# All five engine queues reordered call by call, and the last gate product split by columns, in a hybrid attention, pooling and FFN block

### What is the reference?

```python
def reference(x, p, ...):                       # x: (1, 1024, 1024) float32
    h = x
    a = rmsnorm(h, ln_mix); z = a @ w_in
    q, k, v, g_out, g_lr, u = split(z)          # 256, 256, 512, 512, 16, 512 columns
    gk = log_sigmoid(g_lr @ w_gate_lr + b_gate) / 16
    o = gla_chunked(q, k, v, gk)                # S_t = exp(gk_t) S_{t-1} + k_t v_t ; o_t = q_t S_t, 4 heads
    o = rmsnorm(o, gla_norm) * silu(g_out)
    y_pool = multiscale_pool(u, w_pool, pool_scale)   # trailing means of 2, 4, 8, 16 rows
    h = h + concat(o, y_pool) @ w_out
    f = rmsnorm(h, ln_ffn)
    h = h + (silu(f @ w_ffn_gate) * (f @ w_ffn_up)) @ w_ffn_down      # 1024 -> 2816 -> 1024
    e = rmsnorm(h, ln_ple)
    h = h + sigmoid(e @ w_ple_gate) * (p @ w_ple_proj)
    return rmsnorm(h, ln_final)
```

### What was edited?

The order of the calls in the queues of SyncE, ScalarE, VectorE and TensorE is rewritten over the whole kernel; the FFN loop is written out call by call. At the start the second half of the key weights is loaded ahead of `h`; ScalarE squares `h` before it casts tile 1, and VectorE makes all eight low parts of the key weights and the variance of the core's own rows before the low part of tile 0. The warming products go from 10 to 8. At the end the second column half of the gate product is made as two quarters of 256 columns in banks of their own, the sigmoid's table is loaded ahead of the root, the last square runs on VectorE, and the output is scaled and stored as 640 columns (VectorE) and 384 (ScalarE).

```diff
-WARM = 10
+WARM = 8
...
+        TAIL = [slice(0, HALF), slice(HALF, HALF + FB), slice(HALF + FB, D)]
+        TAIL_GATE = [pb[4][:], pb[5][:, 0:FB], pb[1][:, 0:FB]]
+        TAIL_EMBEDDING = [pb[2][:], pb[3][:, 0:FB], pb[3][:, FB:2 * FB]]
...
             key_weights(0)
             tile_t(0)
             sp.dma_start(small[:, N_GAIN:N_SMALL], dr["small"][:, N_GAIN:N_SMALL]).then_inc(small_landed, 16)
+            sp.dma_start(w_gl[RANK:RANK + 1, :], dr["b_gate"]).then_inc(gate_w_landed, 16)
+            key_weights(1)
             sp.dma_start(h[:], dr["x_k"][0]).then_inc(own_landed, 16)
-            key_weights(1)
             tile_t(1)
             tile_k(1)
+            sp.dma_start(w_gl[0:RANK, :], dr["w_gate_lr"][0]).then_inc(gate_w_landed, 16)
             piece("q")
-            sp.dma_start(w_gl[RANK:RANK + 1, :], dr["b_gate"]).then_inc(gate_w_landed, 16)
-            sp.dma_start(w_gl[0:RANK, :], dr["w_gate_lr"][0]).then_inc(gate_w_landed, 16)
-            sp.dma_start(suffix_raw[:], dr["suffix"]).then_inc(suffix_landed, 16)
             tile_t(2)
             sp.dma_start(xh_raw[:], dr["x_ht"].rearrange("p (k n) -> p k n", k=KT)).then_inc(xh_landed, 16)
             tile_k(2)
+            tile_t(3)
             sp.dma_start(c_sums_raw[:], dr["sums"]).then_inc(sums_landed, 16)
-            tile_t(3)
-            sp.dma_start(win_own[:], dr["win_own"]).then_inc(win_landed, 16)
+            piece("u0")
             tile_k(3)
-            piece("u0")
+            sp.dma_start(suffix_raw[:], dr["suffix"]).then_inc(suffix_landed, 16)
             piece("u1")
             sp.dma_start(c_masks[:], dr["masks"].rearrange("p (l i) -> p l i", l=NL)).then_inc(masks_landed, 16)
+            sp.dma_start(x_halo[:], dr["x_h"]).then_inc(x_halo_landed, 16)
+            sp.dma_start(p_raw[:], dr["p_t"]).then_inc(p_landed, 16)
             tile_t(4)
-            sp.dma_start(gn_row[:], dr["gla_norm"].broadcast_to([P, DV])).then_inc(row_landed, 16)
+            sp.dma_start(win_own[:], dr["win_own"]).then_inc(win_landed, 16)
+            tile_k(4)
+            sp.dma_start(w_pl[:], dr["w_pool"][0].rearrange("g c d -> c g d")).then_inc(win_landed, 16)
             sp.dma_start(win_halo[:], dr["win_halo"]).then_inc(win_landed, 16)
-            sp.dma_start(x_halo[:], dr["x_h"]).then_inc(x_halo_landed, 16)
...
-            sp.dma_start(dr["out"][:, half(0)], y_out[:, half(0)]).then_inc(y_stored, 16)
+            sp.dma_start(dr["out"][:, 0:D - 3 * P], y_out[:, 0:D - 3 * P]).then_inc(y_stored, 16)
...
+            def sigmoid_table():
+                A.preload_act_table(ACT.Sigmoid)
+
+            def gate_sigmoid(m):
+                act.wait_ge(root_ready, NORM_AT[R_E] + 1)
+                act.wait_ge(pg_filled, m + 1)
+                A.activation(sig[:, TAIL[m]], TAIL_GATE[m], ACT.Sigmoid, scale=rs[:, R_E:R_E + 1]
+                             ).then_inc(sig_ready, 1)
+
+            def root_table():
+                A.preload_act_table_set(LOGEXP)
+
+            def y_square(m):
+                act.wait_ge(h3_ready, m + 1)
+                A.activation(h_sq[:, TAIL[m]], h[:, TAIL[m]], ACT.Square, accum_out=y_ss[:, m:m + 1]).then_inc(y_squared, 1)
+
+            def last_part():
+                act.wait_ge(y_gained, 3)
+                act.wait_ge(root_ready, NORM_AT[R_Y] + 1)
+                A.activation(y_out[:, D - 3 * P:D], y_out[:, D - 3 * P:D], ACT.Copy, scale=rs[:, R_Y:R_Y + 1]).then_inc(y_ready[1], 1)
+                act.wait_ge(y_ready[1], 1)
+                act.dma_start(dr["out"][:, D - 3 * P:D], y_out[:, D - 3 * P:D]).then_inc(y_stored, 16)
+
+
+            tile_high(0)
+            key_weights_high()
+            own_square()
+            tile_high(1)
+            root_guess(0)
+            own_high()
+            tile_square(1)
+            token_high(1)
+            tile_high(2)
+            soften(0)
+            root_guess(1)
...
+            chunk_silu(10)
+            piece_high("pg0")
+            chunk_high(10)
+            piece_high("pg1")
+            root_table()
+            e_part_high(0)
+            piece_high("pg2")
+            piece_high("pg3")
+            e_square()
+            e_part_high(1)
             root_guess(R_E)
-            A.preload_act_table(ACT.Sigmoid)
-            act.wait_ge(root_ready, NORM_AT[R_E] + 1)
-            for n in range(2):
-                act.wait_ge(pg_filled, n + 1)
-                A.activation(sig[:, half(n)], pb[4 + n][:], ACT.Sigmoid, scale=rs[:, R_E:R_E + 1]).then_inc(sig_ready, 1)
-                if n == 1:
-                    A.preload_act_table_set(LOGEXP)
-                act.wait_ge(h3_ready, n + 1)
-                A.activation(h_sq[:, half(n)], h[:, half(n)], ACT.Square, accum_out=ss[:, R_Y + n:R_Y + n + 1]
-                             ).then_inc(y_squared, 1)
+            sigmoid_table()
+            gate_sigmoid(0)
+            gate_sigmoid(1)
+            y_square(0)
+            gate_sigmoid(2)
+            y_square(1)
+            root_table()
             root_guess(R_Y)
-            act.wait_ge(y_gained, 2)
-            act.wait_ge(root_ready, NORM_AT[R_Y] + 1)
-            A.activation(y_out[:, half(1)], y_out[:, half(1)], ACT.Copy, scale=rs[:, R_Y:R_Y + 1]).then_inc(y_ready[1], 1)
-            act.wait_ge(y_ready[1], 1)
-            act.dma_start(dr["out"][:, half(1)], y_out[:, half(1)]).then_inc(y_stored, 16)
+            last_part()
...
+            def gate_apply(m):
+                dve.wait_ge(sig_ready, m + 1)
+                V.tensor_tensor(sig[:, TAIL[m]], sig[:, TAIL[m]], TAIL_EMBEDDING[m], ALU.mult
+                                ).then_inc(ple_ready, 1)
+                dve.wait_ge(ple_ready, m + 1)
+                V.tensor_tensor(h[:, TAIL[m]], h[:, TAIL[m]], sig[:, TAIL[m]], ALU.add).then_inc(h3_ready, 1)
+
+            def final_gain(m):
+                dve.wait_ge(fin_landed, 16)
+                dve.wait_ge(h3_ready, m + 1)
+                V.tensor_tensor(y_out[:, TAIL[m]], h[:, TAIL[m]], fin_row[:, TAIL[m]], ALU.mult).then_inc(y_gained, 1)
+
+            def last_square():
+                dve.wait_ge(h3_ready, 3)
+                V.scalar_tensor_tensor(out=h_sq[:, TAIL[2]], in0=h[:, TAIL[2]], scalar=1.0, in1=h[:, TAIL[2]], op0=ALU.mult,
+                                       op1=ALU.mult, accum_out=y_ss[:, 2:3]).then_inc(y_squared, 1)
+
+            def y_sum():
+                dve.wait_ge(y_squared, 3)
+                V.tensor_reduce(ss[:, R_Y:R_Y + 1], y_ss[:], axis=mybir.AxisListType.X, op=ALU.add).then_inc(y_scaled, 1)
+                dve.wait_ge(y_scaled, 1)
+                variance(R_Y, D)
+
+            def first_part():
+                dve.wait_ge(root_ready, NORM_AT[R_Y] + 1)
+                dve.wait_ge(y_gained, 3)
+                V.tensor_scalar(y_out[:, 0:D - 3 * P], y_out[:, 0:D - 3 * P], rs[:, R_Y:R_Y + 1], None, ALU.mult).then_inc(y_ready[0], 1)
+
 
             dve.wait_ge(gain_landed, 16)
+            key_weights_low()
+            variance(0, D)
             tile_low(0)
-            key_weights_low()
+            own_folded()
             tile_low(1)
-            variance(0, D)
-            own_folded()
             root(0)
             key_take(0)
+            own_low()
+            variance(1, D)
             rank_take(0)
-            variance(1, D)
-            root(1)
-            own_low()
             tile_low(2)
             gate_log(0)
...
             piece_low("pg2")
             parted(1, e_high, e_lo, e_raw, e_hi, e_low)
+            variance(R_E, D)
             piece_low("pg3")
-            variance(R_E, D)
             root(R_E)
-            for n in range(2):
-                dve.wait_ge(sig_ready, n + 1)
-                V.tensor_tensor(sig[:, half(n)], sig[:, half(n)], pb[2 + n][:], ALU.mult).then_inc(ple_ready, 1)
-                dve.wait_ge(ple_ready, n + 1)
-                V.tensor_tensor(h[:, half(n)], h[:, half(n)], sig[:, half(n)], ALU.add).then_inc(h3_ready, 1)
-            def final_gain(n):
-                V.tensor_tensor(y_out[:, half(n)], h[:, half(n)], fin_row[:, half(n)], ALU.mult).then_inc(y_gained, 1)
-
-            dve.wait_ge(fin_landed, 16)
-            dve.wait_ge(h3_ready, 2)
+            gate_apply(0)
+            gate_apply(1)
             final_gain(0)
-            dve.wait_ge(y_squared, 2)
-            V.tensor_tensor(ss[:, R_Y:R_Y + 1], ss[:, R_Y:R_Y + 1], ss[:, R_Y + 1:R_Y + 2], ALU.add).then_inc(y_scaled, 1)
-            dve.wait_ge(y_scaled, 1)
-            variance(R_Y, D)
+            gate_apply(2)
+            last_square()
+            y_sum()
             final_gain(1)
+            final_gain(2)
             root(R_Y)
-            dve.wait_ge(root_ready, NORM_AT[R_Y] + 1)
-            dve.wait_ge(y_gained, 1)
-            V.tensor_scalar(y_out[:, half(0)], y_out[:, half(0)], rs[:, R_Y:R_Y + 1], None, ALU.mult).then_inc(y_ready[0], 1)
+            first_part()
...
+            def gate_embedding(k0):
```

(531 more changed lines are left out.)

381 lines of the change are left out of this document (69 added, 312 removed).

### What does the profiler show before the change?

The page is one execution under the profiler, slowest core; times in us unless marked ns, Lnnn a source line. Parts: engine busy times, 40 slices in busy tenths (PEclk is TensorE's granted clock), DMA queues, the critical chain, the costliest instruction groups (busy, mean ns, idle before and its releaser), DMA issues.

```text
span 256.7 us, 3250 instructions; the slowest of 8 cores (249.5 to 256.7 us)
## 1 busy us (share of the span) xinstructions
PE 240.2 (94%) x1216; PEld 190.6 (74%) x1216; DVE 196.0 (76%) x268; ACT 166.5 (65%) x228; POOL 4.1 (2%) x11
## 2 busy tenths in 40 slices
PE   7979899999999999999998999999999999988960
PEld 3567678777997989898875666878888888866740
DVE  0474899786898567998867698798898889755944
ACT  1486578251997377994535885768677867656563
POOL 2002100000000000000000000000000000000000
PEclk9997998999997799999999999999999999999995
DMA  6998998608877120657999999999999999991002
GB/s 177 283 313 248 329 315 266 237 0 289 299 271 260 51 121 1 231 200 243 305 331 328 355 341 342 347 346 343 341 347 351 333 327 300 327 384 49 3 0 82
DMA packets 12050, 64.29 MB, mean 250 GB/s; under 512 B 1489, under 2 KB 2658, under 8 KB 5762
## 3 DMA queue, kind: packets, MB, share of 16 engines
q1 hardware_dynamic: 11746, 63.80, 74.1%
q10 hardware_dynamic: 288, 0.28, 0.3%
HBM read 63.54 MB, written 0.52 MB: 250 GB/s over the span
## 4 chain that ended last, share of the span: by engine, by line
PE 77%; DVE 10%; DMA 5%; issue 3%; ACT 3%; SPq 1%; DVEq 0%; ACTq 0%
PE two_banks L1151 75%; DMA xt_raw<-x_t 5%; DVE w_lo L754 3%; DVE xt_lo L742 1%; PE two_banks L1466 1%; DVE k_lev L866 1%; ACT w_hi L469 1%; PE two_banks L1436 1%; DVE h L1131 1%; DVE sig L1129 1%; DVE h L1070 1%; PE two_banks L1189 1%; DVE y_out L1133 1%; ACT sig L704 1%; DVE e_lo L1081 0%
## 5 line engine op out<-in xcount | busy, mean ns | idle before, releaser
L754 DVE TENSOR_TENSOR w_lo<-w_raw,w_hi 128x2048 fp32r<-128x2048 f32 x45 | 102.3, 2288 | 11.4 <-ACT w_hi L469 11.2
L469 ACT CAST w_hi<-w_raw 128x2048 fp32r<-128x2048 f32 x45 | 85.1, 1910 | 1.1 <-DMA w_raw<-w 1.0
L1151 PE MATMUL two_banks<-w_hi,f_hi 128*128 128x512 f32 x76 | 31.0, 408 | 0.0
L1151 PE MATMUL two_banks<-w_hi,f_lo 128*128 128x512 f32 x76 | 30.1, 396 | 0.0
L1151 PE MATMUL two_banks<-w_lo,f_hi 128*128 128x512 f32 x76 | 29.8, 392 | 0.0
L1151 PE MATMUL two_banks<-wk_hi,xt_hi 128*128 128x272 f32 x64 | 21.1, 329 | 1.9 <-DVE xt_lo L742 1.8
L1151 PE MATMUL two_banks<-wk_lo,xt_hi 128*128 128x272 f32 x64 | 20.1, 314 | 0.0
L1151 PE MATMUL two_banks<-wk_hi,xt_lo 128*128 128x272 f32 x64 | 20.1, 314 | 0.0
L1151 PE MATMUL two_banks<-w_hi,gu_hi 128*128 128x512 f32 x44 | 18.3, 417 | 0.0
L1151 PE MATMUL two_banks<-w_lo,gu_hi 128*128 128x512 f32 x44 | 17.4, 396 | 0.0
L1151 PE MATMUL two_banks<-w_hi,gu_lo 128*128 128x512 f32 x44 | 17.4, 395 | 0.0
(11 more groups left out here) (195 smaller groups left out, 488.1 us busy)
## 6 DMA issues: line engine op xcount, KB each, us to landing
w_raw<-w SPq DMA_DIRECT2D x49, 1024.0 KB, 11.6
xt_raw<-x_t SPq DMA_DIRECT2D x7, 512.0 KB, 5.2
xk_raw<-x_k SPq DMA_DIRECT2D x7, 512.0 KB, 6.2
wk_raw<-w_k SPq DMA_DIRECT2D x2, 544.0 KB, 7.0
x_own<-x_t SPq DMA_DIRECT2D x1, 512.0 KB, 6.1
h<-x_k SPq DMA_DIRECT2D x1, 512.0 KB, 7.9
c_sums_raw<-sums SPq DMA_DIRECT2D x1, 512.0 KB, 7.1
c_masks<-masks SPq DMA_DIRECT2D x1, 512.0 KB, 13.7
```

Of the source, the lines that this page charges most:

```text
L469: A.copy(w_hi[s][:], w_raw[s][:]).then_inc(w_high, 1)
L754: V.tensor_tensor(w_lo[s][:], w_raw[s][:], w_hi[s][:].bitcast(F32), ALU.subtract).then_inc(w_low, 1)
L1151: return nc.tensor.matmul(bank, left, right, start=start, stop=stop, skip_group_check=True)
```

### What were the times without the change?

| | before |
|---|---|
| time, median of 3 runs | 256.95 us (255.61 to 261.21) |
| the profiled execution's own time | 258.51 us |
| its span on the slowest core | 256.7 us (the cores: 249.5 to 256.7) |
| TensorE busy, VectorE busy, ScalarE busy | 240.2, 196.0, 166.5 us |
| chain that ended last | TensorE 77%, VectorE 10%, DMA 5%, issue 3%, ScalarE 3% |
| DMA | 64.29 MB, mean 250 GB/s |
| low part of one piece on VectorE | 45 times, mean 2288 ns |
| 512-column products of the FFN's gate and up weights | 228 in three groups, mean 392 to 408 ns, overlapping |

### What was predicted before the run?

TensorE was taken to bound the kernel from about 40 to 235 us. The sum 257 + 0.5 (start) - 1.6 (tail) - 0.5 gave about 255.4 us; the forecast was 255.2 us, 250.5 to 259.5 in 8 cases of 10.

### Faster or slower?

The changed kernel took 263.72 us against 257.27 us (medians of four runs each), so it is slower. Ahead of the tail the profiled execution is some 7 us late against that of the kernel before (slowest core beside slowest core), and the tail gives 1.6 us back.

A forecast was written before the change was run, and what follows sets the result against it.

The forecast's parts named there:

- tile 0 would start near 15 us: At the start: TensorE begins tile 0 some 3 us later, as its low part is made only by 15 us.
- this would cost only 0.5 us: The start's term in the sum: 0.5 us lost in all from the new order of calls.
- the first gate product would end about where it did: At the start: an earlier root of tile 0 makes up for its later start, so this product ends about unchanged.
- tile 1, expected at about 18 us: At the start: TensorE begins tile 1 at about 18 us, 0.8 us later than 17.24 us before.
- the median would stay tied to a few cores with a dip in the clock: Granted clock: the slowest core is the one whose clock dips, nothing surely ends those dips; no term in the sum.
- the strongest way to the other side: Start: longer TensorE idle before tile 0 lowers every core's clock, later loads, 260 us; slower by over 2% had 0.09.
- The tail: At the end: earlier sigmoids and quarters bring the final scaling from 253.15 to near 251.6 us, about 1.6 us gained.
- halved with their columns: In the tail: with quarters at the end, each later step after the sigmoids start is half as long.
- the middle would hardly matter: From about 40 to 235 us: same TensorE products, only interleaved differently, so almost nothing expected, perhaps 0.5 us.
- a wait of 0.5 us: In the FFN: perhaps 0.5 us where its last chunks now wait for one another; the sum has - 0.5.

### Why was the prediction wrong?

It forecast 255.2 us, no change by 2%; the kernel took 263.72 us and was 2.8% slower. (Its own sum came to 255.4 us; it gives no reason for the 0.2 us between.) The main cause of the loss is the new start. VectorE makes the low part of the core's own tile 0 only after all low parts of the key weights and a variance that waits for the square of h; TensorE waits for it 3.7 to 5.4 us on the eight cores (0.5 to 2.1 us for the low parts of tiles before), and everything up to the first masks comes late: the first mask step of the attention began at 44.6 instead of 37.0 us (medians of the two traces). With the whole start put back the median core (the median of the spans of single cores over all runs) took 254.4 us instead of 258.5 on the same chip (252.6 before the change): 4.1 of 5.9 us. With the low part of tile 0 alone put back ahead of those of the key weights it took 254.8 us. The new start put alone into the kernel before made its median core 3.3 us slower (2.4 us against that kernel on the same chip).

- That tile 0 would start near 15 us was right (15.59 us on the slowest core). That this would cost only 0.5 us, because the first gate product would end about where it did, is the step that failed: that product ended at 24.5 instead of 21.4 us. The sum left out that tile 0 would run at half rate, so that tile 1, expected at about 18 us, began at 20.5 us (16.9 before). It also left out that the load of tile 2's rows waits for the end of tile 0: it was issued at 20.7 instead of 15.7 us, DMA moved nothing from 18 to 20 us on the slowest core, and the third tile's keys were taken at 34.4 instead of 29.5 us. (The times without a core are medians of the eight cores in the two traces.)
- That the median would stay tied to a few cores with a dip in the clock was wrong. The lower clock came to all eight cores: right behind the idle time the granted clock was 0.50, which is 1.2 GHz. The prediction named this, with the late loads, as the strongest way to the other side, and put 260 us on it, just outside the range that it gave 8 cases of 10 and still 3.7 us short; its sum has no term for it. It took the dips for a matter of the slowest core, and not for something that a longer wait would bring to all.
- How much is the clock and how much the order? With 13 instead of 8 warming products ahead of tile 0, which fill most of the idle time and move no other call, the clock at tile 0 stayed at 1.00, the cores' median clock rose from 0.968 to 0.979 (0.980 before the change), and the median core came down by 1.9 us, from 258.5 to 256.6 (on another chip, which can shift this by up to 0.9 us). The 4.0 us that stayed came at nearly the granted clock of before, so it does not explain them; the late start itself makes up a part of them, since putting the one call back gave 3.7 us and filling the gap 1.9.
- The tail was forecast right: 1.6 us expected, and from the last FFN residual to the final scaling it went from 18.08 to 16.47 us on the slowest cores. Its steps were not halved with their columns, though: a sigmoid of 256 columns took 0.47 us, one of 512 columns 0.69 us.
- That the middle would hardly matter was wrong too (the text speaks of a wait of 0.5 us, the sum takes 0.5 us off for it). With the whole start put back the median core is at 254.4 us, 1.8 us over the kernel before in spite of the better tail, so the rest of the order loses some 3.4 us. A wait for the rounded suffix matrix (a constant that sums the decays) at 36 to 38 us looked like it. With that matrix loaded early in the changed kernel the median core gained 1.7 us, but with the start put back and the matrix early as well it stayed at 254.4 us. The FFN is one place: the stretch from the residual before it to the residual behind it grew from 99.4 to 100.9 us, and with the start put back it is still 100.8 us (medians of the eight cores in the traces). No core's clock fell from 92 us to the tail in these traces, so some 1.4 of the 3.4 us are the order of the FFN and not the clock. Where the other 2 us lie was not isolated and stays open.

### What carries over to other kernels?

Before moving a call in an in-order queue, ask what it gates two steps on: here one low part decided when TensorE started, when SyncE's next load went out and which clock TensorE got. A reorder that costs little on the chain may lengthen the idle time ahead of TensorE on every core; price that at half rate for the products behind it. If work for TensorE can't come earlier, fill the gap ahead of it: five more warming products gave back 1.9 us here.

### What did the runs show of the hardware?

An idle time of TensorE was followed by the lower clock with some regularity: in the changed kernel with only the low part of tile 0 put back ahead of the key weights, the five cores that waited 2.2 us or longer ahead of tile 1 all fell to it, and the three that waited 1.7 to 1.8 us didn't; in the kernel before, core 2 fell to it after 1.8 us. The Trainium skill says that a clock gate lets through a share of the pulses "based on how busy the PE has been recently" (TensorE: Matmul & The Clock Gate, Part 1: The HAM clock gate); the 0.50 right behind the 5.24 us of idle time agrees with that.

Unexpected is that it also fell where TensorE shows no idle time at all. Stretches of core 2 of the kernel before (busy time, products, granted clock):

```profile
78.00:80.00 2.00, 2.00 (x14) 1.00 0.65 145
80.00:82.00 2.00, 2.00 (x7) 0.54 1.01 379
82.00:84.00 2.00, 2.00 (x9) 0.50 0.78 328
```

TensorE is busy for the whole of each stretch, and the clock halves at 80 us. Core 3 of the changed kernel shows the same at 80 us (0.51). What TensorE does ahead of the fall and at it are the pooling's products of 128 and of 16 columns. The first and the last rows of them on core 2 of the kernel before:

```profile
77.86 0.39 PE L1151 MATMUL two_banks<-win_own,u_tok 128*128 128x128 f32 x2
...
80.56 0.60 PE L1151 MATMUL two_banks<-win_halo,u_halo 32*128 32x16 f32 x2
```

In the nine traces of this case the clock fell on 50 of 72 cores within 1.3 us of the end of these products, before or after it: on two of eight in the kernel before, on seven of eight in the changed one and on six of eight with its start put back. That these products bring it on is not shown, as no run changed them, and neither is why fewer cores fell there in the kernel before.
